# A transformer layer with a top-2 expert mixture: input transposes spread over eight banks, and one row lookup moved behind a matmul block

## The chip, the cores and the metric

The kernel runs on one core of a Trainium2 chip. The metric is the device time of one execution in microseconds (us). The engines of a core run side by side and wait for one another through semaphores: TensorE (PE in the profile, with its weight loads as PEld), VectorE (DVE), ScalarE (ACT), GpSimd (POOL) and SyncE (SP), which issues most DMAs.

## The reference

One layer over 512 tokens of width 1024, in float32. What is computed:

```
proj = x @ w_in                      # 1024 -> 2564 columns, the last 4 (w_f) are forget gates
ya, yb, yc, yd = forgetting attention, dilated attention, short convolution, pooling (256 columns each)
mix = concat(ya, yb, yc, yd) @ w_o
x1 = layer_norm(ALPHA * x + mix)
comb = route(x1)                     # 16 experts in 4 groups, best group, then top 2 inside it
for e in range(16):
    h = silu(x1 @ w_gate[e]) * (x1 @ w_up[e])
    out += comb[:, e] * (h @ w_down[e])
return layer_norm(ALPHA * x1 + out)
```

## The kernel before, in words

Every engine has one program, written out by hand in the order in which it runs; semaphores alone join them. A matmul in full precision is made of parts: a value is rounded to a "high" part (H, by ScalarE) and its remainder is the "low" part (L, by VectorE, value minus H), and TensorE multiplies H by H, L by H and H by L.

**Start.** SyncE sends the four 128-token tiles of x (tile 0, then the 128x128 identity, then tiles 1 to 3), then w_f and b_f, then blocks of w_in. TensorE turns x (L650) so that channels lie on partitions: eight units (NX = 8), two a tile, of four 128x128 transposes each, one PSUM bank a unit. `start_unit(n)` hands out `unit_bank[n % 2]`, banks 0 and 1 by turns, and from the third unit on waits first until unit n-2 has been emptied. ScalarE rounds each unit to xT_H (L1698); VectorE then subtracts it from the same bank to get xT_L (L1126) and thereby frees the bank. After the eight units ScalarE rounds w_f (L1701) and VectorE makes its low part (L1129). TensorE waits for the last two units and both parts of w_f, and runs 24 matmuls of 512 columns for the forget gates (L661 to L663), then the projections (L692, L693, L697). ScalarE and VectorE split the weight pieces for these ahead of it (L1709, L1135).

**Middle.** Attention blocks, projections and output projection follow, then normalisation, router and the choice of experts.

**Experts.** Each expert takes up to 96 tokens. Four steps prepare its rows: `mark_slots` on VectorE makes a one-hot matrix in one of two buffers; `find_rows` on TensorE (four small matmuls, L914) turns it into token numbers in a PSUM bank, after waiting until the numbers of the expert before have been taken out (`idx_ready`); `number_rows` on VectorE takes them out (L1424); GpSimd gathers the rows from memory (L2060) into xg[0] or xg[1]. `turn_rows` (L925) turns a gathered tile, ScalarE and VectorE split it (L1904, L1439). Then come up (low weights L980, high weights L1027 and L1028), gate (high L941 and L942, low L945), the turn of h (L932) and down (L953, L959). While expert e is multiplied, ScalarE rounds and VectorE splits the weights of expert e+1, and SyncE loads those of e+2 and e+3. Each engine calls its part through `experts`: expert 0 is called with ahead = 4, experts 1 to 12 with ahead = 3, and 13, 14, 15 with 2, 1, 0. The low part of expert 0's up product and its whole gate product are done ahead of that. Between them and expert 0's body TensorE turns expert 1's rows and runs find_rows for experts 2 and 3, and VectorE runs number_rows for both ahead of its body.

Of the kernel before, what the change touches and what calls it, by code (L numbers as in the profile page):

```python
# [25 lines left out]
F32 = mybir.dt.float32  # L26
# [4 lines left out]
ALU = mybir.AluOpType  # L31
# [3 lines left out]
P = 128  # L35
# [33 lines left out]
NX = 2 * NT  # L69
# [50 lines left out]
C_IDENT = 0  # L120
# [36 lines left out]
def build(nc, x, w_in, b_f, conv_w, pool_w, pool_scale, w_o, ln1_g, ln1_b, w_router, router_bias,  # L157
# [15 lines left out]
    with ExitStack() as ctx:  # L173
# [7 lines left out]
        def rounded(name, region, first, n):  # L181

            return nc.alloc_sbuf_tensor_at(name, [P, n], F32R, offset=start[region] + 4 * first)
# [31 lines left out]
        xT_L = rounded("xT_L", "x_sb", 0, NC * S)[:, :].rearrange("p (t c q) -> p t c q", t=NT, c=NC)  # L215
# [100 lines left out]
        ident = cst[:, C_IDENT:C_IDENT + P]  # L316
# [6 lines left out]
        def piece(n):  # L323
            at[0] += n
            return small[:, at[0] - n:at[0]]

        w_f = piece(NC * 4).rearrange("p (c n) -> p c n", c=NC)
        at[0] += NC * 8

        wf_parts = rounded("wf_parts", "small", NC * 4, NC * 8)[:, :].rearrange("p (c n) -> p c n", c=NC)  # L330
# [52 lines left out]
        bank = [ctx.enter_context(nc.psum_tensor(f"bank{b}", [P, 512], F32)) for b in range(8)]  # L383
        unit_bank = bank[0:2]
# [8 lines left out]
        def turn_y_bank(t, half):  # L393
# [7 lines left out]
        ident_in, wf_in, consts_in, select_in = sem("ident_in"), sem("wf_in"), sem("consts_in"), sem("select_in")  # L401
# [8 lines left out]
        xt_high, wf_high, wf_low, in_high, in_low = (sem("xt_high"), sem("wf_high"), sem("wf_low"), sem("in_high"),  # L410
                                                     sem("in_low"))
# [89 lines left out]

        @block.sync
        def _(sp):
            for t in range(NT):
                sp.dma_start(x_sb[:, t, :], x_v[t]).then_inc(x_in[t], 16)
                if t == 0:
                    sp.dma_start(ident, consts[:, C_IDENT:C_IDENT + P]).then_inc(ident_in, 16)
            sp.dma_start(w_f, w_in_v[:, :, 10 * GW:10 * GW + 4]).then_inc(wf_in, 16)
            sp.dma_start(bf_b, b_f.broadcast_to([P, 4])).then_inc(wf_in, 16)

# [125 lines left out]
        def _(pe):  # L636
            def start_unit(n):

                if n >= 2:
                    unit_emptied(pe, n - 2)  # L640
                return unit_bank[n % 2]
# [3 lines left out]
            for n in range(NX):  # L645
                t, half = n // 2, n % 2
                pe.wait_ge(x_in[t], 16)
                o = start_unit(n)
                for c in range(4):
                    mm = nc.tensor.transpose(o[:, c * P:(c + 1) * P],  # L650
                                             x_sb[:, t, (4 * half + c) * P:(4 * half + c + 1) * P], ident)
                mm.then_inc(unit_full, 1)
# [265 lines left out]
            def find_rows(e, b):  # L918
                pe.wait_ge(onehot_ready, e + 1)
                pe.wait_ge(idx_ready, e)  # L920
                token_numbers(idx_bank[0:CAP, 0:1], onehot[b]).then_inc(idx_full, 1)
# [72 lines left out]
            pe.wait_ge(xl_ready, 1)  # L994
            turn_rows(xg[1]).then_inc(xg_full, 1)
            find_rows(2, 0)
            find_rows(3, 1)

            def turn_hot(src, o):

# [14 lines left out]
            def expert(e, i, b, ahead):  # L1015
                if 1 <= ahead <= 3:

                    pe.wait_ge(rows_in[1 - b], i * 16 + 16 * (b + 1))
                    turn_rows(xg[1 - b]).then_inc(xg_full, 1)


                if ahead <= 3:
                    up_low_parts(e, b)
                for c in range(NC):
                    if c % 2 == 0:
                        pe.wait_ge(up_high, e * 4 + c // 2 + 1)
                    nc.tensor.matmul(u_bank[0:CAP, :], xH[b][:, c, :], up_H[:, c, :], start=False, stop=False)  # L1027
                    mm = nc.tensor.matmul(u_bank[0:CAP, :], xL[b][:, c, :], up_H[:, c, :], start=False,  # L1028
                                          stop=(c == NC - 1))
                mm.then_inc(u_full, 1)  # L1030
                if ahead == 3:
                    find_rows(e + 3, 1 - b)
                if ahead == 0:
                    pe.wait_ge(hot_ready, 1)
                    turn_hot(hot, xg_bank[0]).then_inc(hot_turned, 1)
                    stay_awake(1, xg_bank[1])
                if ahead >= 1:

                    pe.wait_ge(xh_ready, e + 2)
                    pe.wait_ge(xl_ready, e + 2)  # L1040
                    if ahead == 4:
                        pe.wait_ge(silu_ready, 1)
                    times_high(g_bank, 1 - b, gate_H, gate_high, e + 1)
                pe.wait_ge(h_ready, e + 1)
                turn_h().then_inc(turned_h, 1)
                if ahead == 0:
                    stay_awake(5, xg_bank[1])
                if ahead >= 1:
                    for c in range(NC):
                        if c % 2 == 0:  # L1050
                            pe.wait_ge(gate_low, e * 4 + c // 2 + 5)
                        mm = times_low(g_bank, 1 - b, gate_L[1 - b][:, c, :], c, c == NC - 1)
                    mm.then_inc(g_full, 1)

                pe.wait_ge(hh_ready, e + 1)
                pe.wait_ge(hl_ready, e + 1)
                down_project(b, e * 4).then_inc(y_full, 1)
# [54 lines left out]
        def _(dve):  # L1112
# [10 lines left out]
            for n in range(NX):  # L1123
                c = slice(4 * (n % 2), 4 * (n % 2) + 4)
                dve.wait_ge(xt_high, n + 1)
                nc.vector.tensor_tensor(xT_L[:, n // 2, c, :], unit_bank[n % 2][:, :].rearrange("p (c q) -> p c q", c=4),  # L1126
                                        xT_H[:, n // 2, c, :].bitcast(F32), ALU.subtract).then_inc(unit_dve, 1)
            dve.wait_ge(wf_high, 1)
            nc.vector.tensor_tensor(wf_parts[:, :, 4:8], w_f, wf_parts[:, :, 0:4].bitcast(F32),  # L1129
                                    ALU.subtract).then_inc(wf_low, 1)  # L1130

            def split_low(k):

# [288 lines left out]
            def number_rows(e, b):  # L1422
                dve.wait_ge(idx_full, e + 1)
                nc.vector.tensor_scalar(idx[b][0:CAP, :], idx_bank[0:CAP, 0:1], S / 2, None, ALU.add)\  # L1424
                    .then_inc(idx_ready, 1)
# [80 lines left out]
            gates_silu = act_g[0:CAP, :]  # L1506

            number_rows(2, 0)
            number_rows(3, 1)

            def expert(e, i, b, ahead):
                if ahead == 3:
                    dve.wait_ge(idx_full, e + 2)
                    mark_slots(e + 3, onehot[1 - b]).then_inc(onehot_ready, 1)
                if ahead == 2:
                    weigh_choices()
                if 1 <= ahead <= 3:
                    split_rows(e + 1, 1 - b)
                if ahead == 2:
                    place_choices()  # L1520
                if ahead == 1:
                    mark_slots(e + 1, hot).then_inc(hot_ready, 1)
                    find_results()
                if ahead >= 1:
                    split_gates(e + 1, 1 - b)

                if ahead == 0:
                    for c in range(2):
                        split_down(e, b, c)
                dve.wait_ge(u_full, e + 1)  # L1530
                dve.wait_ge(silu_ready, e + 1)
                nc.vector.tensor_tensor(gates_silu, u_bank[0:CAP, :], gates_silu, ALU.mult).then_inc(h_ready, 1)
                if ahead == 3:

                    number_rows(e + 3, 1 - b)
                if 1 <= ahead <= 3:
                    for c in range(3):
                        split_down(e, b, c)
                dve.wait_ge(hh_ready, e + 1)
                nc.vector.tensor_tensor(hL[:, :], h_bank[:, 0:NF * CAP], hH[:, :].bitcast(F32), ALU.subtract)\  # L1540
                    .then_inc(hl_ready, 1)
                if ahead == 0:
                    for c in range(2, NF):
                        split_down(e, b, c)
                if 1 <= ahead <= 3:
                    split_down(e, b, 3)
                if ahead >= 1:
                    split_ups(e + 1, 1 - b)
# [138 lines left out]
        def _(act):  # L1687
# [8 lines left out]
            for n in range(NX):  # L1696
                act.wait_ge(unit_full, n + 1)
                nc.scalar.copy(xT_H[:, n // 2, 4 * (n % 2):4 * (n % 2) + 4, :],  # L1698
                               unit_bank[n % 2][:, :].rearrange("p (c q) -> p c q", c=4)).then_inc(xt_high, 1)
            act.wait_ge(wf_in, 32)  # L1700
            nc.scalar.copy(wf_parts[:, :, 0:4], w_f).then_inc(wf_high, 1)  # L1701

            def split_high(k):

# [426 lines left out]
```

## Time and profile before

| what | value |
|---|---|
| median of 3 runs | 585.1 us |
| the three runs | 585.1, 581.81, 586.68 us |
| the profiled execution's own time | 585.09 us |
| its span in the trace | 583.0 us |
| mean granted TensorE clock | 0.962 |
| PE busy, DVE busy, ACT busy, POOL busy | 533.0, 413.8, 336.6, 95.5 us |

Times in the rows count from the start of the span. The profiled execution took 2.1 us more than its span, for what lies around it. A busy share is an average over the whole run; which engine sets the time in one stretch is read from the chain of work that ended last and from what each engine waited for there.

### The profile page before, as it was taken

The page shows a single profiled execution, that of the slowest core. Times are in us where ns is not written, and L with a number is a line of the kernel's source. Part 1 is how long each engine was busy: PE and PEld are TensorE (multiplying, and loading weights), DVE is VectorE, ACT ScalarE, POOL GpSimd, SP SyncE. Part 2 cuts the span into 40 slices and gives each one's busy share as a digit, 9 for nine tenths or more (in the row PEclk, how much of TensorE's full clock was granted, in tenths as well). Part 3 has the DMA queues.
Part 4 walks back from the last instruction along what each step waited for, and adds up shares of the span by engine and source line. Part 5 has one row for each costly group of instructions (what it writes and reads, how often), then busy time and mean ns, then how long its engine had stood idle before and what let it go on. Part 6 is the DMA issues. An engine that isn't in the chain of part 4 may idle for free.

```text
span 583.0 us, 7382 instructions
## 1 busy us (share of the span) xinstructions
PE 533.0 (91%) x2672; PEld 390.9 (67%) x2672; DVE 413.8 (71%) x630; ACT 336.6 (58%) x499; POOL 95.5 (16%) x59
## 2 busy tenths in 40 slices
PE   5899999999999999588999999999999999998920
PEld 4467776877587888576777677777777776665710
DVE  3433544446653576765888988889888899988787
ACT  3333443435325235735877887877978778876371
POOL 0000000570000000013022220122210222000674
PEclk9999999999999999578999999999999999999975
DMA  8722220380007933379999999999999999970713
GB/s 274 219 72 74 72 74 7 109 319 1 1 1 279 411 142 108 147 259 353 350 378 382 386 397 359 378 388 401 398 373 387 386 401 410 376 302 15 245 70 144
DMA packets 39411, 143.51 MB, mean 246 GB/s; under 512 B 8244, under 2 KB 18612, under 8 KB 35288
## 3 DMA queue, kind: packets, MB, share of 16 engines
q1 hardware_dynamic: 36296, 132.14, 60.5%
q0 software_dynamic: 2944, 10.49, 5.7%
q10 hardware_dynamic: 144, 0.52, 0.2%
q8 instruction: 17, 0.28, 0.2%
q14 instruction: 10, 0.08, 0.0%
HBM read 133.05 MB, written 10.09 MB: 246 GB/s over the span
## 4 chain that ended last, share of the span: by engine, by line
PE 77%; DVE 8%; DMA 5%; issue 5%; ACT 2%; POOL 1%; SPq 0%; DVEq 0%; POOLq 0%; ACTq 0%
PE bank L953 9%; PE bank L692 5%; PE bank L941 5%; PE bank L945 5%; PE bank L697 5%; PE bank L942 5%; PE bank L693 5%; PE bank L1027 5%; PE bank L1028 5%; PE bank L980 5%; PE bank L959 4%; DMA wbuf<-in_w_up_dram 3%; PE bank L749 2%; PE bank L840 2%; PE bank L925 2%
## 5 line engine op out<-in xcount | busy, mean ns | idle before, releaser
L2060 POOL DMA_INDIRECT v_region<-x_rows,small x16 | 47.2, 2950 | 316.7 <-DVE small L1424 316.1
L1362 DVE TENSOR_TENSOR low_w<-wbuf,up_H 128x1024 fp32r<-128x1024 f32 x64 | 74.1, 1211 | 6.2 <-ACT up_H L1849 6.2
L1456 DVE TENSOR_TENSOR low_w<-wbuf,down_H 128x1024 fp32r<-128x1024 f32 x64 | 75.0, 1211 | 2.3 <-ACT down_H L1916 2.3
L1432 DVE TENSOR_TENSOR low_w<-wbuf,gate_H 128x1024 fp32r<-128x1024 f32 x64 | 74.1, 1219 | 0.0
L1849 ACT CAST up_H<-wbuf 128x1024 fp32r<-128x1024 f32 x64 | 62.3, 1050 | 11.2 <-DMA wbuf<-in_w_up_dram 11.2
L1849 ACT CAST gate_H<-wbuf 128x1024 fp32r<-128x1024 f32 x64 | 62.5, 1061 | 0.0
L1916 ACT CAST down_H<-wbuf 128x1024 fp32r<-128x1024 f32 x64 | 62.4, 1055 | 0.0
L692 PE MATMUL bank<-xT_H,in_H 128*128 128x512 f32 x128 | 53.0, 414 | 0.0
L1027 PE MATMUL bank<-up_H,xH 128*96 128x512 f32 x128 | 51.5, 402 | 0.0
L1028 PE MATMUL bank<-up_H,xL 128*96 128x512 f32 x128 | 51.2, 400 | 0.0
L941 PE MATMUL bank<-gate_H,xH 128*96 128x512 f32 x128 | 51.2, 400 | 0.0
L942 PE MATMUL bank<-gate_H,xL 128*96 128x512 f32 x128 | 50.5, 394 | 0.0
L693 PE MATMUL bank<-xT_L,in_H 128*128 128x512 f32 x128 | 50.2, 392 | 0.0
L953 PE MATMUL bank<-down_H,hH 128*96 128x512 f32 x128 | 40.4, 397 | 2.8 <-issue 2.7
L1945 ACT COPY mix_region<-bank 96x512 f32<-96x512 f32 x30 | 16.0, 584 | 42.8 <-PE bank L959 42.8
L953 PE MATMUL bank<-down_H,hL 128*96 128x512 f32 x128 | 40.1, 394 | 0.0
L1439 DVE TENSOR_TENSOR xL<-bank,xH 128x384 fp32r<-128x384 f32 x32 | 16.4, 553 | 30.7 <-ACT xH L1904 30.7
L1135 DVE TENSOR_TENSOR low_w<-wbuf,in_H 128x1024 fp32r<-128x1024 f32 x20 | 23.9, 1222 | 19.1 <-ACT in_H L1709 19.1
L1763 ACT ACTIVATE attn<-attn,small 128x128 f32<-128x128 f32 (+3 forms) x32 | 17.8, 557 | 28.6 <-DVE small L1192 28.6
L980 PE MATMUL bank<-low_w,xH 128*96 128x512 f32 x128 | 33.8, 407 | 0.0
L945 PE MATMUL bank<-low_w,xH 128*96 128x512 f32 x128 | 33.3, 403 | 0.0
L697 PE MATMUL bank<-xT_H,low_w 128*128 128x512 f32 x128 | 32.4, 395 | 0.0
(217 smaller groups left out, 1037.9 us busy)
## 6 DMA issues: line engine op xcount, KB each, us to landing
wbuf<-in_w_gate_dram SPq DMA_DIRECT2D x16, 2048.0 KB, 13.2
wbuf<-in_w_up_dram SPq DMA_DIRECT2D x16, 2048.0 KB, 17.3
wbuf<-in_w_down_dram SPq DMA_DIRECT2D x16, 2048.0 KB, 13.0
wbuf<-in_w_in_dram SPq DMA_DIRECT2D x10, 1024.0 KB, 6.0
y_rows<-mix_region SPq DMA_DIRECT2D x15, 384.0 KB, 12.3
x_sb<-in_x_dram SPq DMA_DIRECT2D x8, 512.0 KB, 6.1
wbuf<-in_w_o_dram SPq DMA_DIRECT2D x1, 4096.0 KB, 16.7
x_rows<-wbuf SPq DMA_DIRECT2D x4, 512.0 KB, 3.2
```

Source lines behind the costliest of these rows:

```text
L692: nc.tensor.matmul(tile, in_H(k)[:, c, :], xT_H[:, :, c, :], start=(c == 0), stop=False)
L693: nc.tensor.matmul(tile, in_H(k)[:, c, :], xT_L[:, :, c, :], start=False, stop=False)
L941: nc.tensor.matmul(o[0:CAP, :], xH[b][:, c, :], w[:, c, :], start=(c == 0), stop=False)
L942: nc.tensor.matmul(o[0:CAP, :], xL[b][:, c, :], w[:, c, :], start=False, stop=False)
L953: nc.tensor.matmul(y_bank[half][0:CAP, :], part[:, c * CAP:(c + 1) * CAP], down_H[c][:, half * 512:(half + 1) * 512], start=(c == 0 and pa ...
L980: mm = nc.tensor.matmul(u_bank[0:CAP, :], xH[b][:, c, :], up_L[b][:, c, :], start=(c == 0), stop=False)
L1027: nc.tensor.matmul(u_bank[0:CAP, :], xH[b][:, c, :], up_H[:, c, :], start=False, stop=False)
L1028: mm = nc.tensor.matmul(u_bank[0:CAP, :], xL[b][:, c, :], up_H[:, c, :], start=False, stop=(c == NC - 1))
L1362: nc.vector.tensor_tensor(up_L[b][:, c, :], up_w[b][:, c, :], up_H[:, c, :].bitcast(F32), ALU.subtract).then_inc(up_low, 1)
L1432: nc.vector.tensor_tensor(gate_L[b][:, c, :], gate_w[b][:, c, :], gate_H[:, c, :].bitcast(F32), ALU.subtract).then_inc(gate_low, 1)
L1456: nc.vector.tensor_tensor(down_L[b][:, c, :], down_w[b][:, c, :], down_H[c].bitcast(F32), ALU.subtract).then_inc(down_low, 1)
L1849: nc.scalar.copy(high[:, c, :], w[:, c, :]).then_inc(high_ready, 1)
```

## The change

Five edits:

- SyncE sends the identity ahead of all tiles of x.
- The eight units of the turned input go to the eight PSUM banks, one each. Their wait for emptied banks is gone.
- The rounding of w_f, and its low part, are placed after unit 6 of the eight (n = NX - 2) instead of after the last.
- TensorE's find_rows(3, 1) is taken out of the stretch ahead of the experts and runs inside expert 0's body, behind its up matmuls, as for the later experts (`ahead >= 3`).
- VectorE's number_rows(3, 1) moves with it: from ahead of expert 0's body into it, behind the product of gate and up (L1532).

```
         def _(sp):
+            sp.dma_start(ident, consts[:, C_IDENT:C_IDENT + P]).then_inc(ident_in, 16)
             for t in range(NT):
                 sp.dma_start(x_sb[:, t, :], x_v[t]).then_inc(x_in[t], 16)
-                if t == 0:
-                    sp.dma_start(ident, consts[:, C_IDENT:C_IDENT + P]).then_inc(ident_in, 16)
...
                 pe.wait_ge(x_in[t], 16)
-                o = start_unit(n)
+                o = bank[n]
...
             find_rows(2, 0)
-            find_rows(3, 1)
...
-                if ahead == 3:
+                if ahead >= 3:
                     find_rows(e + 3, 1 - b)
...
-                nc.vector.tensor_tensor(xT_L[:, n // 2, c, :], unit_bank[n % 2][:, :].rearrange("p (c q) -> p c q", c=4),
+                nc.vector.tensor_tensor(xT_L[:, n // 2, c, :], bank[n][:, :].rearrange("p (c q) -> p c q", c=4),
                                         xT_H[:, n // 2, c, :].bitcast(F32), ALU.subtract).then_inc(unit_dve, 1)
-            dve.wait_ge(wf_high, 1)
-            nc.vector.tensor_tensor(wf_parts[:, :, 4:8], w_f, wf_parts[:, :, 0:4].bitcast(F32),
-                                    ALU.subtract).then_inc(wf_low, 1)
+                if n == NX - 2:
+                    dve.wait_ge(wf_high, 1)
+                    nc.vector.tensor_tensor(wf_parts[:, :, 4:8], w_f, wf_parts[:, :, 0:4].bitcast(F32),
+                                            ALU.subtract).then_inc(wf_low, 1)
...
             number_rows(2, 0)
-            number_rows(3, 1)
...
-                if ahead == 3:
+                if ahead >= 3:
 
                     number_rows(e + 3, 1 - b)
...
-                               unit_bank[n % 2][:, :].rearrange("p (c q) -> p c q", c=4)).then_inc(xt_high, 1)
-            act.wait_ge(wf_in, 32)
-            nc.scalar.copy(wf_parts[:, :, 0:4], w_f).then_inc(wf_high, 1)
+                               bank[n][:, :].rearrange("p (c q) -> p c q", c=4)).then_inc(xt_high, 1)
+                if n == NX - 2:
+                    act.wait_ge(wf_in, 32)
+                    nc.scalar.copy(wf_parts[:, :, 0:4], w_f).then_inc(wf_high, 1)
```

## Rows read from the trace of the kernel before

**Rows 1.** The page: busy time by engine, and the chain by engine.
```profile
PE 533.0 (91%) x2672; PEld 390.9 (67%) x2672; DVE 413.8 (71%) x630; ACT 336.6 (58%) x499; POOL 95.5 (16%) x59
...
PE 77%; DVE 8%; DMA 5%; issue 5%; ACT 2%; POOL 1%; SPq 0%; DVEq 0%; POOLq 0%; ACTq 0%
```

**Rows 2.** Chain of waits, 0 to 30 us: start us, length us, what.
```profile
1.66 5.95 DMA x_sb<-in_x_dram
...
7.66 1.13 PE bank L650 x4
...
14.82 0.59 ACT xT_H L1698
...
15.44 0.69 DVE xT_L L1126
...
16.38 0.59 PE bank L661
```

**Rows 3.** Instructions in order of time, 0 to 26 us: start, length, engine, what.
```profile
4.24 1.97 PE L650 MATMUL bank<-cst,x_sb 128*128 128x128 f32 x8 [4.24 <-DMA cst<-in_consts_dram]
...
9.66 0.58 ACT L1698 CAST xT_H<-bank 128x512 fp32r<-128x512 f32 x1 [0.27 <-PE bank L650]
...
10.26 1.94 PE L650 MATMUL bank<-cst,x_sb 128*128 128x128 f32 x8 [0.64 <-DVE xT_L L1126]
...
15.30 0.22 ACT L1701 CAST wf_parts<-small 128x32 fp32r<-128x32 f32 x1
15.42 3.89 ACT L1709 CAST in_H<-wbuf 128x1024 fp32r<-128x1024 f32 x4
...
16.05 0.18 DVE L1129 TENSOR_TENSOR wf_parts<-small,wf_parts 128x32 fp32r<-128x32 f32 x1
...
19.71 0.40 PE L663 MATMUL bank<-xT_H,wf_parts 128*4 128x512 f32 x1
```

**Rows 4.** Line 505, the issues of x tiles 2 and 3 (at 2.1 and 2.6 us).
```profile
DMA to landing us min/median/max: 6.8/7.3/7.8
```

**Rows 5.** Instructions in order of time, 256 to 300 us.
```profile
262.77 0.30 PE L914 MATMUL bank<-small,cbc_region 128*96 128x1 bf16 x4
...
263.71 3.89 ACT L1849 CAST gate_H<-wbuf 128x1024 fp32r<-128x1024 f32 x4
...
264.80 0.14 DVE L1424 TENSOR_SCALAR small<-bank 96x1 uint32<-96x1 f32 x1
...
265.51 4.62 DVE L1432 TENSOR_TENSOR low_w<-wbuf,gate_H 128x1024 fp32r<-128x1024 f32 x4
...
270.78 0.69 DVE L1532 TENSOR_TENSOR local_region<-bank,local_region 96x512 f32<-96x512 f32 x1 [0.65 <-PE bank L1028]
```

**Rows 6.** Chain of waits, 257 to 498 us.
```profile
265.09 0.31 PE bank L914 x4
265.40 0.45 PE bank L1027
...
270.52 0.23 PE bank L1028
274.44 0.33 PE bank L932 x4
...
276.64 3.70 PE bank L953 x16
...
282.19 0.66 PE bank L925 x8
...
497.49 0.66 PE bank L925 x8
```

**Rows 7.** Busy time by stretch of 1 us: PE, PEld, DVE, ACT, POOL, then granted clock.
```profile
266.00:267.00 1.00, 1.00 (x4) 0.62 (x3) 1.00 (x2) 1.00 (x2) 0.69 (x2) 0.50 1.03 442
```

**Rows 8.** Line 2060, the row gather issued at 265.2 us.
```profile
DMA to landing us min/median/max: 11.4/11.4/11.4
```

**Rows 9.** Line 592, the load of expert 2's gate weights, issued at 262.3 us.
```profile
DMA to landing us min/median/max: 14.4/14.4/14.4
```

## The prediction

> **What bounds the kernel now.** The page first: TensorE is busy 533.0 of 583.0 us, and 77% of the chain that ended last lies on it [rows 1]. So only what moves TensorE's program moves the end, and the two places of the change are read in the chain of waits, then instruction by instruction.
>
> At the start TensorE waits for x. Tile 1 is issued at 1.66 us and lands 5.95 us later, at 7.61; its transposes start at 7.66 [rows 2]. From there the chain goes round a ring: TensorE turns a unit, ScalarE rounds it, VectorE subtracts, and with only two banks TensorE may start tile 2 at 10.26, released by VectorE after 0.64 us of idling [rows 3]. The last unit is rounded at 14.82, its low part starts at 15.44, and the forget-gate matmuls start at 16.38 [rows 2].
>
> At the experts TensorE has done find_rows(2) at 263.07 (262.77 + 0.30) [rows 5]. Its next instruction is find_rows(3), at 265.09 [rows 6]: it shares one PSUM bank with find_rows(2) and waits until VectorE has taken those numbers out, which VectorE does at 264.80, behind the splitting of expert 1's rows [rows 5]. This is 2.02 us of idling (265.09 less 263.07). Behind it stand the up matmuls, which need nothing of it. They begin at 265.40, the last one starts at 270.52 and takes 0.23, so the sixteen end at 270.75, in 5.35 us [rows 6]; sixteen matmuls of the same 512 columns take 3.70 in the down product [rows 6]. The granted clock tells why: 0.50 in the microsecond after 266 [rows 7], the 1.2 GHz level, after an idle stretch broken only by one lookup of 0.3 us.
>
> After that TensorE is the bound: expert 1's rows are turned at 282.19, expert 13's at 497.49 [rows 6], 17.94 us an expert over 12 experts. What is gained ahead of expert 1 is kept, as long as weights and gathered rows still come in time.
>
> **The start, step by step.** Tile 1 has the same bytes and the same number of issues ahead of it (tile 0 and the identity, now the other way round), so 7.66 stays. Tile 0 is issued one place later, about 0.45 us. Its transposes began at 4.24 and took 1.97 for eight [rows 3]; even half a microsecond late they end at 6.7, covered by the wait for tile 1. The identity's earlier place therefore buys nothing.
>
> From 7.66 TensorE no longer waits for banks. Eight transposes take 1.97, the first four 1.13 [rows 2, 3], so a further unit costs 0.84 to 0.85. Tile 2 lands at 2.1 + 6.8 = 8.9 and tile 3 at 2.6 + 7.8 = 10.4 [rows 4]; TensorE reaches them at 7.66 + 1.70 = 9.36 and at 11.07. Neither holds it. The last unit is full at 8.79 + 5 x 0.85 = 13.04, where 14.80 stands now: 1.76 earlier. ScalarE needs 0.58 a unit [rows 3] and VectorE 0.69 [rows 2], both below 0.85, so they follow. Behind the last unit, rounding and low part take what they took, 1.33. The low part of w_f stood behind the last unit and cost the chain 0.11 of its 0.18 us [rows 3]; placed one unit earlier it falls into VectorE's waiting time (0.85 less 0.69 leaves 0.16, so some 0.05 is left over). The rounding of w_f, 0.22 on ScalarE [rows 3], fits into 0.85 less 0.58. I take 1.80 us: forget-gate matmuls from 14.58.
>
> The later work keeps its cover: the four weight pieces are rounded from 15.42 to 19.31 [rows 3], and if they can't start earlier because their blocks come in when they do, they are still done before the 24 forget-gate matmuls end at 21.8. Bounds: 0.1 us if the arrival of tiles 2 and 3 drifts with the banks (nothing but w_f is saved), 2.3 us if TensorE turns fast enough for VectorE's 0.69 a unit to pace (5 x 0.16 less the leftover, some 0.5 more).
>
> TensorE's clock in this stretch: a 96-column transpose takes 0.083 us (0.66 for eight) in the experts [rows 6], 128 columns would be 0.11, and here it is 0.21: the 1.2 GHz level. The forget-gate matmuls start at it too: eight of them fill 16.38 to 19.71, 0.42 each, and then they come at 0.23 [rows 2, 3]. The transposes before them, from 4.24 to 14.80, had left the clock where it was. The Trainium skill, "TensorE: Matmul & The Clock Gate", Part 4, says that transpose mode doesn't count as the engine being busy. By that rule the denser transposes would lift nothing, the eight slow matmuls stay, and the sum is the 1.80 that I take; the trace agrees so far, since its transposes lifted nothing. The same page's "Why this matters" section wants continuous work for the full clock, and counted with transposes that would be the first rival below.
>
> **The experts, step by step.** Without find_rows(3) in the way the up matmuls start at 263.07 and run at the full rate, since TensorE then has no gap ahead of them: 3.70, to 266.77. Then find_rows(3), still 0.31: its numbers' predecessor was taken out at 264.94, its one-hot matrix made long before. The gate matmuls start at 267.08 and not at 270.75. That is 3.67 us: 2.02 of waiting and 1.65 of clock.
>
> Who must keep up: expert 1's rows are split by 264.88. ScalarE rounds the gate weights from 263.71 to 267.60 [rows 5], a quarter each 0.97, and TensorE uses a quarter in 0.93 from 267.08, behind it. VectorE loses number_rows(3) from ahead of its gate split and starts that at 265.0 and not 265.51: done at 269.6. Then comes the product for h, 0.69, which waited 0.65 for the up matmuls [rows 5]: now done at 270.3, and TensorE asks for it at 270.78 (274.44 [rows 6] less 3.67), 0.5 us of margin. number_rows(3) stands behind that product, 0.14, ahead of the low part of h, which waits for TensorE's turn anyway. Its gather on GpSimd goes out at 270.6, five microseconds later than now; only expert 3 needs it, near 296. Expert 2's gather keeps its time: 265.2 plus 11.4 is 276.6 [rows 8], and TensorE asks at 282.19 less 3.67, 278.5: 1.9 us of margin. Expert 2's gate weights land at 262.3 + 14.4 = 276.7 [rows 9], needed behind that turn. Later loads are issued on TensorE's progress and move with it. Bounds of this part: 2.0 (another fall of the clock takes the 1.65) and 3.67.
>
> **Sum.** 1.80 + 3.67 = 5.47 us from the profiled execution's 585.09, which stands at the median of 585.1: 579.6 us.
>
> **The rivals.**
> - *The denser transposes lift the clock* and it holds through the 1.5 us between the last transpose and the first matmul: eight matmuls save 0.19 each, 1.5, and VectorE paces the units, 0.5. Total 7.5: 577.6. For it: TensorE turns 24 blocks without a gap, where there were gaps before. Against: they lifted nothing before, and 2.02 us of near idleness dropped the clock at 265.
> - *Part of the gain is swallowed*: tiles 2 and 3 come later or the clock falls once more. 0.1 + 3.67 gives 581.3; 1.80 + 2.0 gives 581.3 too; both 583.0. For it: landing times and clock falls differ from run to run, and the three runs lie 4.9 us apart.
> - *The banks don't matter*, VectorE and the landings pace the start: 581.3, counted in the rival before.
> - *Slower*: expert 2's gather. TensorE comes 3.67 us earlier to a row that lands when it did. From a landing later than 278.5 it waits; the whole gain of 5.47 is gone at a landing of 284.0, less the clock's fall of some 1.6 in such a gap, so from 282.4, a gather of 17.2 us. At 20 us it costs 6.7 + 1.6, and the time is 587.9. Against: 11.4 here, and one gather fewer beside it in the queue.
>
> **How the numbers follow.** Forecast 579.6 with a chance of 0.55, faster clock 0.15, part swallowed 0.24, slower 0.06. The range takes the rivals on both sides but the slower one: 577.4 to 583.1. A change of 1%, 5.85 us (below 579.25), is about what a measurement of this kernel can tell. The forecast lies 0.4 us short of that, so I give 0.27 of its 0.55 to faster by over 1%, with the 0.15 of the fast clock: 0.42. Slower by over 1% (above 590.95) takes a gather of over 23 us: half of that rival, 0.03. Within 1% stands the rest, 0.28 + 0.24 + 0.03 = 0.55.
>
> **What would show it.** Right: in the trace after, TensorE turns 24 transposes without a gap from 7.7 to about 12.8, L661 starts near 14.6, eight of the forget-gate matmuls take 0.42; L1027 starts within 0.1 us of the end of L914 at the experts, with a granted clock of 1.00 and 3.70 for sixteen; L925 of expert 1's body starts some 5.5 us earlier. Wrong: idling on L650 for an x tile, a wait on L932 for L1532, or on L925 for the gather.

## The result, and the profile after

The kernel after takes 576.63 us (median of four runs, 576.28 to 578.39), the kernel before 584.15 on the same chip (581.81 to 586.68): a ratio of 0.9868, 95% interval 0.9836 to 0.9899. This is faster by over 1%, 3.0 us below the forecast of 579.6, and 0.8 below the lower end of the range. The profiled execution took 576.5 with a span of 574.5, where the span was 583.0 before: 8.5 less, where 5.47 was forecast.

The page of the kernel after, busy time by engine and the chain by engine:

```profile
PE 527.9 (92%) x2672; PEld 388.0 (68%) x2672; DVE 413.2 (72%) x630; ACT 336.7 (59%) x499; POOL 95.5 (17%) x59
...
PE 83%; DVE 6%; issue 5%; DMA 2%; ACT 2%; POOL 0%; DVEq 0%; POOLq 0%; SPq 0%; ACTq 0%
```

Against [rows 1], TensorE has as many instructions but is busy 5.1 us less, and its part of the chain grows from 77% to 83%: some of the gain is waiting that went, some is the same matmuls running faster.

**The start.** The chain of waits of the kernel after, 0 to 30 us:

```profile
1.20 3.46 DMA x_sb<-in_x_dram
4.80 4.56 PE bank L649 x20
9.38 0.59 ACT xT_H L1696
10.00 1.89 DVE xT_L L1124 x3
...
11.89 0.10 DVE wf_parts L1128
...
12.69 0.40 PE bank L660
13.09 0.23 PE bank L661
...
18.41 0.24 PE bank L691
```

and its instructions in order of time (PEld is TensorE's weight load, here one for each transpose):

```profile
4.77 3.27 PEld L649 LDWEIGHTS bank<-cst,x_sb 128*128 128x128 f32 x16 [4.77 <-issue]
8.38 1.17 PEld L649 LDWEIGHTS bank<-cst,x_sb 128*128 128x128 f32 x8 [0.34 <-DMA x_sb<-in_x_dram]
9.81 0.86 PEld L649 LDWEIGHTS bank<-cst,x_sb 128*128 128x128 f32 x8 [0.27 <-DMA x_sb<-in_x_dram]
...
4.80 6.11 PE L649 MATMUL bank<-cst,x_sb 128*128 128x128 f32 x32 [4.80 <-DMA x_sb<-in_x_dram]
12.69 0.40 PE L660 MATMUL bank<-xT_H,wf_parts 128*4 128x512 f32 x1 [1.78 <-DVE xT_L L1124]
```

Three things differ from [rows 2, 3]. All 32 transposes run from 4.80 to 10.91 almost in one piece: neither a full bank nor tile 1 holds TensorE, and the weight loads wait only briefly, 0.34 and 0.27 us, for tiles 2 and 3. The first 16 loads take 3.27 us, 0.20 each; the last eight take 0.86, 0.11 each. And the forget-gate matmuls run at 0.23 from the second on, where eight took 0.42 before. They start at 12.69 and not 16.38, 3.69 earlier. The 24 of them take 5.7 us and not 7.2. The projections then start 5.17 us earlier (18.25 against 23.42).

**Up to the counting.** The gap grows from 5.17 to 7.21 at the counting of the tokens (L903, 243.25 before, 236.04 after). Of this, 1.58 arises at the end of the router's logits. The chains of waits, first before, then after:

```profile
233.72 4.45 PE bank L869 x24
...
243.25 0.44 PE bank L904 x10
```

```profile
228.10 2.87 PE bank L868 x24
...
236.04 0.43 PE bank L903 x10
```

It is the same work, at half the rate in most of it before: the granted clock between 234 and 236 us was 0.68 there. The remaining 0.46 (5.17 + 0.46 + 1.58 = 7.21) lies scattered over the stretch between. A second profile of the kernel after (g2 below) has the fall inside the same matmuls, 4.64 us for the 24, so the 1.58 is not the change's.

**The experts.** The kernel after, instructions in order of time:

```profile
255.59 0.30 PE L913 MATMUL bank<-small,cbc_region 128*96 128x1 bf16 x4
255.76 0.46 PE L1025 MATMUL bank<-up_H,xH 128*96 128x512 f32 x1
...
259.52 0.30 PE L913 MATMUL bank<-small,cbc_region 128*96 128x1 bf16 x4
259.69 0.46 PE L940 MATMUL bank<-gate_H,xH 128*96 128x512 f32 x1
...
262.23 0.68 DVE L1530 TENSOR_TENSOR local_region<-bank,local_region 96x512 f32<-96x512 f32 x1
262.83 0.14 DVE L1423 TENSOR_SCALAR small<-bank 96x1 uint32<-96x1 f32 x1
...
263.47 0.49 PE L931 MATMUL bank<-cst,local_region 96*128 96x96 f32 x4
...
271.22 0.82 PE L924 MATMUL bank<-cst,v_region 96*128 96x96 f32 x8
```

find_rows(2) at 255.59 is followed directly by the up matmuls (255.76), then come find_rows(3) (259.52) and the gate matmuls (259.69). The 2.02 us of waiting of [rows 5, 6] is gone, and so is the low clock of [rows 7]:

```profile
256.00:257.00 1.00, 1.00 (x6) 0.66 (x5) 0.31 (x1) 1.00 (x3) 0.00 (x0) 1.00 0.99 426
```

From the turn ahead of the experts (L924) to the next the way was 19.92 us before (262.11 to 282.03); it is 16.29 now (254.93 to 271.22): 3.63.

**The end.** At that second turn the kernel after is 10.81 us ahead (282.03 less 271.22); at the end of the span it is 8.5. The lead shrinks at the last spreading matmuls. The two kernels, instructions in order of time, before and after:

```profile
551.03 2.84 PE L968 MATMUL bank<-cst 128*128 128x128 f32 x24
...
554.98 0.50 PE L1008 MATMUL bank<-last_yH,hotT 96*128 96x512 f32 x1 [1.11 <-DVE last_yL L1609]
```

```profile
540.27 2.84 PE L967 MATMUL bank<-cst 128*128 128x128 f32 x24
...
547.43 0.50 PE L1006 MATMUL bank<-last_yH,hotT 96*128 96x512 f32 x1 [4.32 <-issue]
```

Before, TensorE idles 1.11 us there, for VectorE; after, 4.32 us, with "issue" in the place of a releaser, and a slow stretch of matmuls behind it (0.43 each). The lead is 10.76 us at the first of these lines, 7.55 at the second (554.98 less 547.43) and 6.1 at the last spreading matmul (558.68 less 552.57). Behind it 2.5 us come back, to 8.5. The chains that ended last, before and after, say why:

```profile
552.17 5.65 DMA wbuf<-y_rows,small
```

```profile
547.43 0.50 PE bank L1006
```

Before, the chain goes there over GpSimd's last gather of output rows, which lands at 557.8, and TensorE has time to spare (in g2, the second trace of after, it goes the same way). Only the late start puts TensorE on it.

### The profile page after: what moved, and what is told of

It reads as the page before. It is cut to its first block, busy times and chain, and to the rows that moved or that the text cites. A ratio compares the mean times of both kernels' runs of the same rounds, so it can differ in the third digit from the quotient of the medians.

```text
span 574.5 us, 7376 instructions
## 1 busy us (share of the span) xinstructions
PE 527.9 (92%) x2672; PEld 388.0 (68%) x2672; DVE 413.2 (72%) x630; ACT 336.7 (59%) x499; POOL 95.5 (17%) x59
## 4 chain that ended last, share of the span: by engine, by line
PE 83%; DVE 6%; issue 5%; DMA 2%; ACT 2%; POOL 0%; DVEq 0%; POOLq 0%; SPq 0%; ACTq 0%
PE bank L952 9%; PE bank L839 5%; PE bank L691 5%; PE bank L940 5%; PE bank L944 5%; PE bank L696 5%; PE bank L941 5%; PE bank L692 5%; PE bank L979 5%; PE bank L1025 5%; PE bank L958 5%; PE bank L1026 4%; PE bank L847 3%; PE bank L748 2%; PE bank L924 2%
```

## The experiments

Each lists its median over the timed runs, and its ratio to the kernel before on the same chip with the 95% interval. The table gives marks of the profiled executions in us from the span's start: first forget-gate matmul, first projection, counting, the three turns of gathered rows (turn 0: expert 0's; turn 1: expert 1's, ahead of the expert bodies; turn 2: expert 2's, at the start of expert 1's body), span.

| kernel | gate | proj. | count | turn 0 | turn 1 | turn 2 | span |
|---|---|---|---|---|---|---|---|
| before | 16.38 | 23.42 | 243.25 | 250.73 | 262.11 | 282.03 | 583.0 |
| after | 12.69 | 18.25 | 236.04 | 243.56 | 254.93 | 271.22 | 574.5 |
| e1 identity first | 15.78 | 23.57 | 241.29 | 248.71 | 259.91 | 279.84 | 581.1 |
| e2 eight banks | 14.86 | 20.41 | 239.20 | 246.52 | 258.74 | 278.64 | 581.7 |
| e3 rows moved | 16.57 | 23.70 | 243.65 | 251.03 | 262.44 | 278.72 | 581.1 |
| e4 start only | 12.93 | 18.48 | 236.46 | 243.80 | 253.13 | 273.05 | 575.4 |
| f1 padded | 12.89 | 19.97 | 239.70 | 247.14 | 258.60 | 274.86 | 576.6 |
| f2 old order | 14.62 | 20.18 | 238.27 | 245.71 | 255.04 | 271.33 | 572.1 |
| f3 awake | 12.70 | 18.25 | 237.02 | 249.29 | 261.38 | 277.67 | 578.4 |
| f4 both | 12.88 | 18.45 | 237.17 | 248.78 | 259.72 | 275.98 | 577.2 |
| g1 before again | 16.70 | 24.46 | 246.12 | 253.56 | 264.53 | 284.36 | 586.5 |
| g2 after again | 13.38 | 18.93 | 238.22 | 245.57 | 256.82 | 273.08 | 574.1 |
| g3 awake, ordered | 12.67 | 18.23 | 235.84 | 244.63 | 253.90 | 270.19 | 573.1 |
| g4 ordered | 12.82 | 18.38 | 236.46 | 244.02 | 256.32 | 272.60 | 576.4 |

### The parts, one by one

**e1_ident_first.** The kernel before with the identity sent first.

```
+            sp.dma_start(ident, consts[:, C_IDENT:C_IDENT + P]).then_inc(ident_in, 16)
             for t in range(NT):
...
-                if t == 0:
-                    sp.dma_start(ident, consts[:, C_IDENT:C_IDENT + P]).then_inc(ident_in, 16)
```

> The kernel before with one edit: the identity is sent ahead of tile 0 of x. Theory A (the place of the identity decides when tile 1 lands): tile 1 lands near 6.2 us instead of 7.6, but with two banks the ring of turning, rounding and subtracting still paces, so tile 1's transposes start near 7.4 and the forget-gate matmuls near 16.1: 0.3 us gained. Theory B (landings vary by chance): tile 1 lands anywhere from 6 to 8 us, nothing is gained, the forget-gate matmuls start at 16.4 or later.

583.69 us, ratio 0.9997 (0.9977 to 1.0017): nothing that can be told. Yet its trace is not the old one. Tile 1, issued at 1.66 as before, lands after 4.4 us and not 5.95. TensorE could start its second tile at 6.1, and is held by the ring of two banks instead:

```profile
7.09 1.94 PE L649 MATMUL bank<-cst,x_sb 128*128 128x128 f32 x8 [0.71 <-DVE xT_L L1125]
...
15.78 0.59 PE L660 MATMUL bank<-xT_H,wf_parts 128*4 128x512 f32 x1 [1.59 <-DVE wf_parts L1128]
...
19.58 0.63 PE L660 MATMUL bank<-xT_H,wf_parts 128*4 128x512 f32 x1
```

The forget-gate matmuls start 0.6 us earlier but run slowly down to the one at 20.43 (0.51), and the projections start where they did (23.57 against 23.42).

**e2_eight_banks.** The kernel before with the eight banks alone: the identity is left second, and w_f last.

```
-                o = start_unit(n)
+                o = bank[n]
...
-                               unit_bank[n % 2][:, :].rearrange("p (c q) -> p c q", c=4)).then_inc(xt_high, 1)
+                               bank[n][:, :].rearrange("p (c q) -> p c q", c=4)).then_inc(xt_high, 1)
```

> The kernel before with one edit: eight banks for the turned units; the identity stays second, w_f stays last. Theory A (place of the identity decides): tile 1 still lands near 7.6, so TensorE idles between tile 0 and tile 1 and turns 24 blocks from 7.66 on. Theory B (chance): tile 1 lands near 6.2 at times. Clock, theory C (unbroken transposes lift the clock): transposes fall from 0.21 to about 0.12 us within the 24 blocks and the forget-gate matmuls start at the full rate, 0.23 each; gain 1.7 + 0.5 + 1.5 = 3.7 us. Clock, theory D (transposes lift nothing, what carried the clock in the kernel after was something else): all at 0.21, eight forget-gate matmuls at 0.42, gain 1.7 us.

580.72 us, ratio 0.9936 (0.9908 to 0.9964).

```profile
7.88 5.38 PE L650 MATMUL bank<-cst,x_sb 128*128 128x128 f32 x24 [1.46 <-DMA x_sb<-in_x_dram]
14.86 0.39 PE L661 MATMUL bank<-xT_H,wf_parts 128*4 128x512 f32 x1 [1.59 <-DVE wf_parts L1129]
```

Here tile 1 is waited for (1.46 us), as the prediction had it for the full change. Behind it 24 transposes run without a gap, and the gate matmuls start 1.52 us earlier, where the sum gave the banks 1.76; tile 1 came 0.22 later here. The transposes do not speed up among themselves, as theory C had it: they stay at 0.22 each, to 13.26. But the gate matmuls, from 14.86, come every 0.23 us from the first. So the banks alone bring the clock term, and the wait for tile 1 is a matter of the identity's place.

**e3_rows_moved.** The kernel before with find_rows(3) and number_rows(3) in expert 0's body.

```
             find_rows(2, 0)
-            find_rows(3, 1)
...
-                if ahead == 3:
+                if ahead >= 3:
                     find_rows(e + 3, 1 - b)
```

> The kernel before with one edit: find_rows(3) and number_rows(3) moved behind expert 0's up matmuls. Theory: L1027 starts at once behind find_rows(2), at full rate; expert 1's body comes 3.7 us earlier; the whole gains 3.7 us, ratio 0.9937. Rival (the tail gives part back, as it did in the kernel after, where the end lay 2.3 us less early than expert 13's body): 1.4 us, ratio 0.998, with TensorE idling about 4 us ahead of the last expert's spreading matmuls.

580.37 us, ratio 0.9922 (0.9894 to 0.9950). From turn 1 to turn 2 it takes 16.28 us and not 19.92: 3.64, the step as predicted.

**e4_start_only.** The kernel after with the rows of expert 3 left where they were: e1 and e2 together, and w_f's new place, which neither of them has.

> The kernel after with the row lookup put back where it was: only the edits at the start. Theory: forget-gate matmuls from 12.7 at full rate, projections from 18.4 as in the kernel after, so 5.2 us gained at the start and kept, and 3.7 more than the kernel after in time: ratio to the kernel before 0.991. Rival (the 1.6 us that the kernel after gained at the logits and the 2.3 that it lost at the tail are part of the shift and not chance): the total is 4.5 and the same two places show again.

578.79 us, ratio 0.9909 (0.9876 to 0.9943). Tile 1 lands at 6.0 and holds nothing; the gate matmuls start at 12.93, the projections at 18.48, 4.94 earlier than before. By the marks at the projections, identity (0 alone) and banks (3.01 alone) give 4.94 together with w_f. No run moves w_f alone; its low part stands in the chain with 0.10 us in the kernel after (at 11.89) and cost 0.11 before, so little of the 1.9 that is left over can be its. f2 below changes the identity's place alone. The identity pays in full only where no ring of banks holds TensorE.

In this profile the whole way from turn 0 to turn 1 is 9.33 us and not 11.4:

```profile
243.80 0.88 PE L924 MATMUL bank<-cst,v_region 96*128 96x96 f32 x8 [1.35 <-DMA v_region<-x_rows,small]
```

Its eight transposes take 0.88 where after's take 1.54: the granted clock reads 1.00 from 243 to 244 us here, and 0.50 in the kernel after in the same microsecond. Two questions were open: is this early clock, and is the late start at the tail (e4 and e2 have it too, with 3.60 and 3.40 us of "issue"), a matter of the program, or of the execution?

### The tail and the clock ahead of the experts

**f1_padded.** The kernel after, with six more waits on TensorE that are already satisfied, so that all its later instructions stand six places further on.

```
-            pe.wait_ge(ident_in, 16)
+            for _ in range(7):
+                pe.wait_ge(ident_in, 16)
```

> The kernel after with six more waits on TensorE ahead of the turned units, on a semaphore that has long been reached: they cost nothing in themselves and put TensorE's later instructions where they stood in the kernel before, which had six waits for banks there. Theory E (the place of the instructions in TensorE's program makes the late fetch at the tail): TensorE waits for the last expert's low part only, about 1 us, ahead of the spreading matmuls, as in the three traces with the old count; these run at 0.23 and not 0.43, and the end comes 2.3 us earlier, ratio 0.996 to the kernel after. Rival F (the row gathers of the tail delay the fetch, by their own timing): the idling of 3.4 to 4.3 us labelled issue stays, and nothing is gained.

576.67 us, ratio 0.9864 (0.9825 to 0.9904): what after has. The tail starts after 1.97 us of idling, labelled with VectorE and not "issue". In its profile eight of the gate matmuls are slow again, in spite of the banks:

```profile
4.98 5.96 PE L650 MATMUL bank<-cst,x_sb 128*128 128x128 f32 x32 [4.98 <-DMA x_sb<-in_x_dram]
12.89 0.59 PE L661 MATMUL bank<-xT_H,wf_parts 128*4 128x512 f32 x1 [1.95 <-DVE xT_L L1125]
...
16.26 0.40 PE L663 MATMUL bank<-xT_H,wf_parts 128*4 128x512 f32 x1
```

The transposes had lifted the clock here too: the first 20 take 4.58 us and the other 12 only 1.38 (5.96 less 4.58), 0.12 each. Then it fell again, and this time the granted clock shows it, 0.93 from 12 to 13 us and 0.50 in the next:

```profile
13.00:14.00 1.00, 1.00 (x3) 0.25 (x2) 0.00 (x0) 0.57 (x1) 0.00 (x0) 0.50 1.09 346
```

What went ahead of the fall was the wait for the last unit, 1.95 us. In the other nine traces with eight banks it is 1.59 to 1.88, and the clock held; one fall does not make a bound of this.

**f2_old_order.** The kernel after with the identity second again.

```
-            sp.dma_start(ident, consts[:, C_IDENT:C_IDENT + P]).then_inc(ident_in, 16)
...
+                if t == 0:
+                    sp.dma_start(ident, consts[:, C_IDENT:C_IDENT + P]).then_inc(ident_in, 16)
```

> The kernel after with the identity sent second again, behind tile 0. Theory A (the identity's place decides when tile 1 lands): tile 1 lands near 7.7 us, not 6.2; TensorE idles after tile 0; the forget-gate matmuls start near 14.6 and not 12.7, at full rate; 1.9 us slower than the kernel after, ratio to the kernel before 0.990. Theory B (chance): tile 1 lands near 6.2 and the time is that of the kernel after.

```profile
8.20 4.70 PE L650 MATMUL bank<-cst,x_sb 128*128 128x128 f32 x24 [1.75 <-DMA x_sb<-in_x_dram]
...
544.97 0.50 PE L1007 MATMUL bank<-last_yH,hotT 96*128 96x512 f32 x1 [1.73 <-DVE last_yL L1608]
```

As expected, tile 1 is waited for again (1.75 us). The gate matmuls start at 14.62 and the projections at 20.18, both 1.93 later than in the first trace of after; against its second (g2 below) it is 1.24. But the total is 575.42 us, ratio 0.9852 (0.9804 to 0.9900): not slower. The rest of this profile ran better by chance, with 9.33 us between turns 0 and 1, and the tail starting on time. The interval is 1% wide, so 1.2 to 1.9 us does not stand out of it: the identity's worth is shown in the marks, not in the total. TensorE's program is the same as after's here and its tail is on time, so the place of the instructions does not decide the late tail.

**f3_awake** and **f4_both.** The kernel after with filler matmuls ahead of the counting and more of them ahead of expert 0's rows, to keep the clock up; f4 has f1's waits as well.

```
             logits(3)
+            for _ in range(18):
+                nc.tensor.matmul(turn_bank[0][:, 0:P], ident, ident, start=True, stop=True)
...
-            stay_awake(7)
+            stay_awake(15)
```

> The kernel after with TensorE kept busy on unused 128x128 products through the routing step: 18 of them ahead of the counting matmuls and 15 in place of 7 ahead of expert 0's rows. Theory G (the clock fell there by want of work, and its fall costs what follows): the granted clock stays at 1.00 through 231 to 249 us, expert 0's rows are turned in 0.88 and not 1.54, the low up matmuls come at 0.23; the two experts' turns lie 9.5 us apart and not 11.5; 2.0 us gained. Rival H (the filler outlasts the waits it fills): the counting matmuls start late by up to 4 us where the clock was already down, and the kernel is slower.

> The kernel after with both edits: six waits on TensorE at the start and the filler through the routing step. If theories E and G hold they add: 4.3 us less than the kernel after, near 572.5 us, ratio 0.980 to the kernel before. If E falls, 574.6; if G falls, 574.3.

Both are slower than after: 581.00 us (ratio 0.9954, 0.9929 to 0.9980) and 580.92 (0.9965, 0.9935 to 0.9994). f3:

```profile
239.86 4.61 DVE L1432 TENSOR_TENSOR low_w<-wbuf,gate_H 128x1024 fp32r<-128x1024 f32 x4
239.95 5.51 POOL L2060 DMA_INDIRECT v_region<-x_rows,small  x1 [117.13 <-DVE small L1424]
...
249.29 1.54 PE L925 MATMUL bank<-cst,v_region 96*128 96x96 f32 x8 [6.35 <-DMA v_region<-x_rows,small]
```

GpSimd's issue of expert 0's gather takes 5.51 us, as long as VectorE's splitting of gate weights that began 0.09 us before it, and a bit more: it ends 1.0 us behind the last of the four splits. TensorE waits 6.35 us for the rows. In the kernel after the same pair:

```profile
239.15 1.12 POOL L2059 DMA_INDIRECT v_region<-x_rows,small  x1 [116.33 <-DVE small L1423]
239.20 4.61 DVE L1431 TENSOR_TENSOR low_w<-wbuf,gate_H 128x1024 fp32r<-128x1024 f32 x4
```

The gather begins 0.05 us ahead of VectorE, and takes 1.12. In f3 and f4, the two kernels with the filler and no order, the two stand 0.14 us the other way; in all other traces the gather is ahead. How the filler shifts them is not shown.

### The order of two engines, and both kernels again

**g1_before_again** and **g2_after_again** are the kernels before and after, unchanged, for a second profile of each.

> The kernel before, unchanged, to show what two executions of one program differ by. If the place of the identity decides, tile 1 lands between 7.5 and 8.2 us again and the forget-gate matmuls start between 16.3 and 17.0 with eight or more at 0.42. If the fall of the clock at the logits (4.45 us for the last 24, against 2.87 in the kernel after) is chance, it may read anything from 2.9 to 4.5 here. Ratio 1.000.

> The kernel after, unchanged. Start as in its first trace: tile 1 by 6.3 us, forget-gate matmuls near 12.7. If the late instruction packet at the tail is chance, TensorE's start of the spreading behind its filler lies anywhere from 3.8 to 7.2 us; if it belongs to this program, at 7.2 again. Ratio to the kernel before 0.987.

g1: 585.27 us, ratio 0.9999 (0.9971 to 1.0028), span 586.5. g2: 576.93 us, 0.9854 (0.9817 to 0.9892), span 574.1. g1 repeats the start of before: tile 1 awaited until 8.0, slow gate matmuls from 16.70. g2 repeats the start of after, 32 transposes almost in one piece from 4.99, gate matmuls at 13.38 and at full rate. Its tail is another one:

```profile
542.08 2.84 PE L967 MATMUL bank<-cst 128*128 128x128 f32 x24
546.87 0.50 PE L1006 MATMUL bank<-last_yH,hotT 96*128 96x512 f32 x1 [1.95 <-DVE last_yL L1607]
```

The same kernel, now without the 4.32 us of "issue". So the late tail is not fixed by the program: it differs between two executions of one.

**g3_awake_ordered** and **g4_ordered.** In both VectorE waits, ahead of its first gate split, until GpSimd has issued the first gather; g3 has the filler as well (13 and 15).

```
+        first_gather = sem("first_gather")
...
+            dve.wait_ge(first_gather, 1)
             split_gates(0, 0)
...
+                if b == 0:
+                    pool.sem_inc(first_gather, 1)
```

> The kernel after with the filler through the routing step (13 ahead of the counting, 15 in place of 7 ahead of expert 0's rows) and one more wait: VectorE starts its splits of expert 0's gate weights only when GpSimd has issued expert 0's gather. Theory I (a gather that GpSimd begins behind the start of VectorE's splits takes 5.5 us to issue and one that begins ahead takes 1.1, and this is what cost the filler kernels 3 us): the gather takes 1.1 us, expert 0's rows are turned 7.5 us after the counting and not 12.3, the clock stays at 1.00, the two experts' turns lie 9.5 us apart: 2 us less than the kernel after, 574.6. Rival (the filler itself delays the gather, by its reads): the gather takes 5 us again, no better than 580.

> The kernel after with that wait of VectorE alone, without the filler. Theory I: the gather was ahead of the splits anyway in the profiled execution, by 0.05 us, so in such an execution nothing changes but a later start of VectorE's splits (1.1 us, with cover until the low gate matmuls); in executions where it lost that race it takes 4.4 us less. So the median is the same or up to 1 us less, and the highest of the runs less. Rival: 1.1 us slower, since VectorE's splits are late for expert 0.

g3, the pair of f3 again:

```profile
238.87 1.12 POOL L2062 DMA_INDIRECT v_region<-x_rows,small  x1 [116.07 <-DVE small L1425]
238.92 4.63 DVE L1433 TENSOR_TENSOR low_w<-wbuf,gate_H 128x1024 fp32r<-128x1024 f32 x4
...
244.63 0.82 PE L926 MATMUL bank<-cst,v_region 96*128 96x96 f32 x8
```

With the order fixed the gather takes 1.12 again. g3 takes 575.47 us, ratio 0.9852 (0.9810 to 0.9895), 5.5 less than f3, whose ratio is 0.9954. g3 differs from f3 in the filler too (13 matmuls ahead of the counting, not 18), and that has a part in it: in f3 the counting starts at 237.02, right behind the filler, in g3 at 235.84. The larger part of the loss in f3, 4.39 us of issue (5.51 less 1.12), is the order of these two engines. The eight transposes run at the full clock without a wait, and turn 1 follows after 9.27 us. g4 takes 576.17, ratio 0.9834 (0.9799 to 0.9869), with 12.30 between turns 0 and 1 and a tail late by 4.17 us of "issue". Neither can be told from after (0.9854 beside them): the intervals overlap almost wholly. As a guard against f3's 5.5 us the wait costs nothing that can be measured.

## Why the prediction was wrong

**The experts' step was right.** It said 3.67 us: the after trace gives 3.63, e3 alone 3.64, and every kernel with the rows moved takes 16.26 to 16.29 from turn 1 to turn 2, every one without 19.8 to 19.93. The granted clock is 1.00 where it was 0.50 [rows 7]. (What the prediction calls expert 1's rows at 282.19 are expert 2's, turned in expert 1's body; no term hangs on it.) Its tightest margin was predicted at 0.5 us: VectorE's product ends at 262.91 (262.23 + 0.68) and TensorE's transposes of it start at 263.47, 0.56 later. Expert 2's gather was issued at 258.04 and landed after 10.4 us, at 268.4; TensorE asked at 271.22. The margin is 2.8 where 1.9 was given, and the slower rival did not come. It was nearer than the sum knew. With number_rows(3) out of the way VectorE's gate split starts at 257.69, ahead of this gather and no longer behind it, and the gather's issue takes 5.06 us where it took 0.91:

```profile
258.04 5.06 POOL L2059 DMA_INDIRECT v_region<-x_rows,small  x1 [15.71 <-DVE small L1423]
```

That the landing stayed within the margin all the same was not worked out beforehand; so far it is luck.

**"Tile 1 has the same bytes and the same number of issues ahead of it …, so 7.66 stays" failed.** The number of issues is the same, but not the landing: 1.66 + 4.5 = 6.2 against 7.61 [rows 2]. In eight traces with the identity first, e1 among them, tile 1 landed at 6.0 to 6.2, in a ninth (g4) at 5.8; in all five with it second, at 7.6 to 8.2. Without the wait at tile 1 the transposes run from 4.80 on. f2 against after gives the price: 1.93 us at the gate matmuls (14.62 less 12.69), or 1.24 against the second trace of after (13.38). The conclusion drawn from it, that the identity's earlier place buys nothing, holds at the projections for the place alone (e1) and not for the change. Why a 64 KB transfer between two of 512 KB costs the second more than one ahead of both is not shown. Coming earlier, TensorE also meets tiles 2 and 3, of which the prediction said that neither holds it: 0.34 and 0.27 us.

**The clock term of the start failed.** The sum kept eight slow gate matmuls. They ran at full rate, worth 1.48 us (18.25 less 12.69 is 5.56, 23.42 less 16.38 is 7.04). By the Trainium skill, "TensorE: Matmul & The Clock Gate", Part 4, transposes don't count as the engine being busy, and I let that settle the point against the rival that had it right. The runs do not bear it out for these instructions (which the trace names MATMUL and LDWEIGHTS; it does not show their mode), and the measurement decides: nine of the ten traces with eight banks (all but f1) have the gate matmuls at full rate from the first; the four with two banks (before, e1, e3, g1) have eight to twelve slow ones. What TensorE did ahead of them was transposes alone: 24 or 32 almost in one piece in the one case (in g4 with stops of 0.25 and 0.40 us), eight at a time with 0.64 us or more between in the other. In after they sped up among themselves, from 0.20 to 0.11 us a load. e2, which changes the banks and nothing else, shows that it is their doing. The rival's mechanism was right at this place, its faster pacing too: in f2 the gate matmuls start 6.42 us behind tile 1's transposes (14.62 less 8.20), where the sum had 6.92 (14.58 less 7.66). But it reckoned from the old wait at tile 1, and so it came out at 577.6. In f1 the clock had risen as well and fell again in a wait of 1.95 us, so this gain is likely and not certain.

**A small term failed with it.** The low part of w_f was to fall into VectorE's waiting time. VectorE paces this stretch now, and it stands in the chain with 0.10 us, as it did with 0.11.

**The sum with both repaired.** 579.6 less 1.9 less 1.5 is 576.2, against 576.63 measured. That this comes so near is partly luck: the sum starts from 585.1, and the kernel before measured 584.15 beside the kernel after. As a gain it is 8.9 against 7.5. Marks agree: 1.80 was to be 3.69 at the gate matmuls, the rest of the projections' 5.17 is the clock. e4 has the start alone at a ratio of 0.9909, 5.3 us, where the sum gave it 1.80.

**What the sum did not hold, and what it is worth.** Between the profiled executions 1.58 us at the logits and 2.3 at the tail went opposite ways. Both vary between executions of one kernel: g2 has slow logits and a tail on time, after the reverse. They are scatter between executions and not the change. The step from turn 0 to turn 1 varies likewise, 9.3 to 12.3 us, with the clock after the wait for expert 0's rows.

**The range** missed by 0.8 us since both failing steps fell on the same side; the 0.95 us by which the kernel before came out lower than 585.1 alone is more than that. Its lower end took the rival's clock alone. The landing had no bound of its own: a landing that depends on what is queued before it was put down as known, though the trace of before could only show it in the old order.

## What to carry to other kernels

A resource that paces (here two banks) hides the worth of everything else beside it: the identity's place was worth 0.6 us at the gate matmuls and nothing at the projections alone, and 1.2 to 1.9 us with the banks, so cost the parts of a change in combination. When an edit permutes transfers, treat each landing behind it as unknown and bound it, even where bytes and count stay. Move a lookup that waits for another engine behind work that waits for nothing: its price was 2.02 us of waiting and 1.65 of clock, and the whole of it came back. Then ask what else moves with it: here a gather slipped behind another engine's work and took 4 us longer to issue.

## What the runs showed of the hardware

- **Transposes and the clock.** 24 or 32 transposes of 128x128 with at most 0.40 us between them brought the following 512-column matmuls to 0.23 us, in nine of ten traces; four groups of eight with 0.64 us or more between left them at 0.42, in the same place of the program. In both, the granted-clock column reads 1.00 (17 to 18 us of before, 6 to 7 of after, both at the slow rate), so before the first rise the level is read from durations, not from that column. Behind the rise the column follows: 0.50 for f1's slow matmuls.
- **A gather's issue beside VectorE.** The same indirect DMA instruction took 1.12 us when it began 0.05 us before a 4.6 us run of VectorE's fp32 splits, and 5.51 when it began 0.09 after. An order forced by a semaphore gave 1.12 again. The 5.51 us covers all four splits and 1.0 more, and TensorE stood still for it. Expert 2's gather shows the same: 0.91 us in the five traces in which it began ahead of the splits, 5.05 or 5.06 in eight of the nine in which it began some 0.35 behind their start (1.65 in g4). The Trainium skill, "SBUF — State Buffer", "Who interferes with whom", states that the two engines share one pair of ports, over which a VectorE instruction with two SBUF inputs contends with a GpSimd instruction that reads SBUF, and that the order of issue decides which of them is blocked. On GpSimd's side the traces agree, but the gather was held over four instructions of VectorE, not one. On VectorE's side no block shows: its four splits take 4.61 us behind the gather's start (after) and 4.61 ahead of it (f3).
- **A late start without a releaser.** In four of the fourteen traces (after, e2, e4, g4) TensorE idles 3.4 to 4.3 us ahead of the last spreading matmuls, with "issue" in the bracket; in the others VectorE stands there, after 1.0 to 2.1 us. VectorE's part ends 0.05 or 0.06 us ahead of the start in four traces (before, f3, f4, g3). In the other ten it was done 0.25 to 3.5 us before. In these ten the start follows another event by 1.50 to 1.53 us each time: the end of a 16 KB packet of the DMA queue that the profile calls "instruction" (q8). In after that packet runs from 545.00 to 545.92, 4.7 us behind the start of the filler, and the matmuls start at 547.43; in g2 it ends at 545.35, and they start at 546.87. That TensorE waits there for its own next instructions fits all fourteen traces, though no run moved the packet. Why it comes early in one execution and late in the next stays open.
